# Encoder memory loaded once and transposed on chip, 20 slots for the weights, and recurrent input products in two halves

## The edit

The load of mem_n goes away. After the scores, 16 transposes of TensorE, four to a bank, turn mem_t into the layout of mem_n; ScalarE copies each bank into the high part, and VectorE subtracts for the low part. The slots over the memory's buffers are 5 instead of 6 and all join at tile 128. In rounds 1 to 6 of the mixer the next round's recurrent input product is done in two halves of four blocks, one ahead of the short branch's products and one behind them, and the engines' order is fitted to it; in the last round the recurrence's gate products come before the window's gates. The diff, cut to its core:

```diff
-MIXER = [("lru", 0)]
-for c in range(KC):
-    MIXER += ([("lru", c + 1)] if c < KC - 1 else []) + [("short", c), ("gates", c), ("lru_gates", c)]
+MIXER = [("lru", 0), ("lru", 1), ("short", 0), ("gates", 0), ("lru_gates", 0)]
+for c in range(1, KC - 1):
+    MIXER += [("lru_half", c + 1), ("short", c), ("lru", c + 1), ("gates", c), ("lru_gates", c)]
+MIXER += [("short", KC - 1), ("lru_gates", KC - 1), ("gates", KC - 1)]
 TW = KC * P
-MIXER_TILES = {"short": 3, "gates": 3, "lru": 1, "lru_gates": 0}
+MIXER_TILES = {"short": 3, "gates": 3, "lru": 1, "lru_half": 0, "lru_gates": 0}
 N_OF = {step: sum(MIXER_TILES[what] for what, _ in MIXER[:i]) for i, step in enumerate(MIXER)}
 N_SCO = 7 * KC
 N_LO = N_SCO + KC
...
 SLOTS = 12
 MORE = 3
-OVER_MEM = 6
+OVER_MEM = 5
 SINGLES = ([("x", 0), ("w", 0), ("x", 1), ("x", 2), ("x", 3)] + [("w", t) for t in range(1, 6)]
            + [("g", 0)] + [("w", t) for t in range(6, 18)] + [("g", 1)])
 N_SINGLE = sum(kind == "w" for kind, _ in SINGLES)
...
 LOADS = SINGLES + [("pair", t) for t in range(N_SINGLE, LAST_PAIR, 2)] + [("w", LAST_PAIR), ("w", LAST_PAIR + 1)]
-JOINS = {68: range(SLOTS, SLOTS + MORE), 114: (SLOTS + MORE, SLOTS + MORE + 1),
-         130: range(SLOTS + MORE + 2, SLOTS + MORE + OVER_MEM)}
+JOINS = {68: range(SLOTS, SLOTS + MORE), 128: range(SLOTS + MORE, SLOTS + MORE + OVER_MEM)}
 X_CHUNKS = 3
 X_STARTS = [0, 2, 4, 6, 7]
 X_ENDS = [2, 4, 6, 7, 8]
...
 B_LO_LAST = 6
 MERGED = ((0, 4), (4, 7), (7, 8))
 B_Q, B_QT = (7, 3), (0, 4, 1, 2, 5, 6, 7, 3)
-B_S, B_T = (0, 4, 1), (2, 5, 6)
+B_S, B_T, B_MN = (0, 4, 1), (2, 5, 0), (7, 3, 6, 4)
 B_Z = (7, 3, 0, 4, 1, 2, 5, 6)
 B_ATT, B_XO = (7, 3), (0, 4)
 B_G, B_U, B_UT = (5, 7), (6, 3), 1
...
         with ExitStack() as region:
             def t_mem(name, shape, dt=F32):
                 return region.enter_context(nc.sbuf_tensor(name, list(shape), dt))
-            mem_t = t_mem("mem_t", [P, KC, NM])
-            mem_n = t_mem("mem_n", [P, NM // P, D])
             mt_hi = t_mem("mt_hi", [P, KC, NM], F32R)
             mt_lo = t_mem("mt_lo", [P, KC, NM], F32R)
+            mem_t = t_mem("mem_t", [P, KC, NM])
             mn_hi = t_mem("mn_hi", [P, NM // P, D], F32R)
             mn_lo = t_mem("mn_lo", [P, NM // P, D], F32R)
         over_mem = later.enter_context(nc.sbuf_tensor("over_mem", [P, OVER_MEM, 2 * TW], F32))
...
             return ps[:, bank, 0:n * WIN].rearrange("p (k t) -> p k t", t=WIN)[:, :, tok]
-        MEM = ((mt_hi, mem_t, memt_loaded), (mn_hi, mem_n, memn_loaded))
-        MEM_LO = (mt_lo, mn_lo)
+        def memn_part(t, i):
+
+            return t[:, i % 2, i // 2 * HALF:(i // 2 + 1) * HALF]
         def half_mem(t, h):
             n = t.shape[1] // 2
...
         FREE = {SLOTS + i: (tile_done, n_lru(KC - 1) + 1) for i in range(MORE)}
-        FREE |= {SLOTS + MORE + i: w for i, w in enumerate(((memlo_ready, 2), (memlo_ready, 4), (scores_done, NG),
-                                                            (scores_done, NG), (z_done, KC), (z_done, KC)))}
+        FREE |= {SLOTS + MORE + i: w for i, w in enumerate(((scores_done, NG), (scores_done, NG), (mem_turned, 4),
+                                                            (z_done, KC), (z_done, KC)))}
         block = ctx.enter_context(nc.Block())
...
                 for j in range(3):
                     tile(N_OF[what, c] + j, ps[:, bank, j * WIN:(j + 1) * WIN], xw)
-            def lru_input(c):
-                if c >= 2:
-                    pe.wait_ge(u_ready, c - 1)
-                pe.wait_ge(lwlo_ready, c + 1)
-                for k in range(KC):
+            def lru_input(c, ks):
+                if ks[0] == 0:
+                    if c >= 2:
+                        pe.wait_ge(u_ready, c - 1)
+                    pe.wait_ge(lwlo_ready, c + 1)
+                for k in ks:
                     if c == 0 and k in X_STARTS:
                         pe.wait_ge(xlo_ready, X_STARTS.index(k) + 1)
                     w = slice(k * P, (k + 1) * P)
                     last = three(ps[:, B_IN[c % 2], :], (lw_hi[:, c % 2, w], lw_lo[:, c % 2, w]), (x_hi[:, k, :], x_lo[:, k, :]),
                                  k == 0, k == KC - 1)
-                last.then_inc(tile_done, 1)
+                if ks[-1] == KC - 1:
+                    last.then_inc(tile_done, 1)
             def lru_gates(c):
...
                 last.then_inc(gates_done, 1)
             for what, c in MIXER:
-                if what == "lru":
-                    lru_input(c)
+                if what == "lru_half":
+                    lru_input(c, range(KC // 2))
+                elif what == "lru":
+                    lru_input(c, range(KC) if c < 2 else range(KC // 2, KC))
                 elif what == "lru_gates":
                     lru_gates(c)
                 else:
...
                     last = three(ps[0:GR, B_S[g], 0:NM], (qt_hi[:, e, rows_g], qt_lo[:, e, rows_g]),
                                  (mt_hi[:, e, :], mt_lo[:, e, :]), e == 0, e == KC - 1)
                 last.then_inc(scores_done, 1)
+            for i, bank in enumerate(B_MN):
+                if bank == B_S[1]:
+                    pe.wait_ge(exp_ready, 2)
+                for j in range(4):
+                    last = nc.tensor.transpose(ps[:, bank, j * P:(j + 1) * P],
+                                               mem_t[:, i // 2 * 4 + j, i % 2 * P:(i % 2 + 1) * P], ident[:, :])
+                last.then_inc(mem_turned, 1)
             for g in range(NG):
                 pe.wait_ge(probs_ready, g + 1)
+                if B_T[g] == B_S[0]:
+                    pe.wait_ge(exp_ready, 1)
                 for m in range(NM // P):
                     last = nc.tensor.transpose(ps[:, B_T[g], m * GR:(m + 1) * GR], probs[0:GR, g, m * P:(m + 1) * P],
                                                ident[0:GR, 0:GR])
                 last.then_inc(probs_turned, 1)
-            pe.wait_ge(memlo_ready, 4)
             pe.wait_ge(ptlo_ready, NG)
             for e in range(KC):
+                if e in (0, 2):
+                    pe.wait_ge(mnlo_ready, 2 + e)
                 cols = slice(e * P, (e + 1) * P)
                 for m in range(NM // P):
                     last = three(ps[:, B_Z[e], 0:ROWS], (mn_hi[:, m, cols], mn_lo[:, m, cols]), (pt_hi[:, m, :], pt_lo[:, m, :]),
...
                 fn(decsq[:, :], dec[:, c % 2, :], ACT.Square).then_inc(decsq_ready, 1)
                 act.wait_ge(m2_ready, c + 1)
                 fn(mult[:, c % 2, :], mult[:, c % 2, :], ACT.Sqrt).then_inc(mult_ready, 1)
-                if c == KC - 1:
-                    act.wait_ge(y_read, 3 * KC)
             def first_tap(c):
...
             round_u(0)
             for c in range(KC):
-                if c < KC - 1:
-                    first_tap(c + 1)
+                if c == 0:
+                    first_tap(1)
                 read_short(c)
                 if c == 0:
                     split_gates(0)
                 if 0 < c < KC - 2:
                     split_lru(c + 2)
-                read_gates(c)
+                if 0 < c < KC - 1:
+                    first_tap(c + 1)
+                if c < KC - 1:
+                    read_gates(c)
                 if c == 0:
                     split_lru(2)
                 if c == 2:
...
                 lru_chain(c)
                 if c < KC - 1:
                     round_u(c + 1)
+            read_gates(KC - 1)
+            act.wait_ge(y_read, 3 * KC)
             fn(ge[:, :, :], ge[:, :, :], ACT.Gelu_apprx_tanh).then_inc(ge_ready, 1)
             act.wait_ge(merged_ready, len(MERGED))
             act.dma_start(mem_t[:, :, :], memt).then_inc(memt_loaded, 16)
-            act.dma_start(mem_n[:, :, :], memn).then_inc(memn_loaded, 16)
             def layer_norm(i):
...
             fn(scrap[:, :], ident[:, 0:1], ACT.Sqrt)
             layer_norm(0)
             fn(scrap[:, :], ident[:, 0:1], ACT.Exp)
-            for i, (hi, raw, here) in enumerate(MEM):
-                act.wait_ge(here, 16)
-                for h in range(2):
-                    fn(half_mem(hi, h), half_mem(raw, h), ACT.Copy).then_inc(memhi_ready, 1)
+            act.wait_ge(memt_loaded, 16)
+            for h in range(2):
+                fn(half_mem(mt_hi, h), half_mem(mem_t, h), ACT.Copy).then_inc(memhi_ready, 1)
             for k in range(2):
                 act.wait_ge(tile_done, N_Q + 4 * k + 4)
                 c0 = 0 if k else FOLD
...
                 act.wait_ge(negmax_ready, g + 1)
                 fn(probs[0:GR, g, :], ps[0:GR, B_S[g], 0:NM], ACT.Exp, bias=mx[0:GR, g:g + 1],
                    accum_out=sums[0:GR, g:g + 1]).then_inc(exp_ready, 1)
+            for i in range(4):
+                act.wait_ge(mem_turned, i + 1)
+                fn(memn_part(mn_hi, i), ps[:, B_MN[i], :], ACT.Copy).then_inc(mnhi_ready, 1)
             for g in range(NG):
                 act.wait_ge(probs_turned, g + 1)
```

(22 more changed lines are left out.)

## The computation

```python
def reference(x, mem, w_in, ...):   # x 512 x 1024, mem 256 x 1024
...
        proj = x @ w_in[l]
        lru_gate, lru_in, sc_b, sc_c, sc_h, g_lru, g_sc = jnp.split(proj, split_idx, axis=-1)
        u = causal_dwconv(lru_in, lru_conv_w[l]) + lru_conv_b[l]
        h = rg_lru(u, w_rgate[l], b_rgate[l], w_igate[l], b_igate[l], lru_lambda[l])
        y_lru = (jax.nn.gelu(lru_gate) * h) @ w_lru_out[l]
        y_sc = (sc_b * causal_dwconv(sc_c * sc_h, sc_conv_w[l])) @ w_sc_out[l]
...
        x = layer_norm(DN_ALPHA * x + merged @ w_mix_out[l], ln1_g[l], ln1_b[l])
        q = (x @ w_q[l]).reshape(bsz, s, N_XHEADS, XHEAD_DIM)
        k = (mem @ w_k[l]).reshape(bsz, n_mem, N_XHEADS, XHEAD_DIM)
        v = (mem @ w_v[l]).reshape(bsz, n_mem, N_XHEADS, XHEAD_DIM)
        scores = jnp.einsum('bshd,bmhd->bhsm', q, k).astype(jnp.float32) * (XHEAD_DIM ** -0.5)
        probs = jax.nn.softmax(scores, axis=-1).astype(v.dtype)
        att = jnp.einsum('bhsm,bmhd->bshd', probs, v).reshape(bsz, s, D_MODEL)
        x = layer_norm(DN_ALPHA * x + att @ w_xo[l], ln2_g[l], ln2_b[l])
        gate = causal_dwconv(x @ w_ffn_gate[l], ffn_conv_w[l]) + ffn_conv_b[l]
        ffn = (jax.nn.gelu(gate) * (x @ w_ffn_up[l])) @ w_ffn_down[l]
```

## Where the time went without the edit

| | before |
|---|---|
| time, median of 2 runs | 328.46 us (327.3 to 329.62) |
| profiled execution, its own time | 326.81 us |
| its span, slowest core | 325.0 us |
| spans of the 8 cores | 321.6 to 325.0 us |
| PE busy (TensorE, products) | 292.5 us, 90% |
| DVE busy (VectorE) | 143.8 us, 44% |
| ACT busy (ScalarE) | 129.9 us, 40% |
| moved by DMA | 102.73 MB, mean 316 GB/s |

### Profiler output for the unedited kernel

One profiled execution on the slowest core, in us unless ns is written; L12 is line 12 of the kernel. 1 busy time (PEld: TensorE's weight loads), 2 busy tenths in 40 slices (PEclk: granted clock), 3 DMA queues, 4 the chain that ended last, 5 costly groups with the idle time before them and its releaser, 6 DMA issues.

```text
span 325.0 us, 10049 instructions; the slowest of 8 cores (321.6 to 325.0 us)
## 1 busy us (share of the span) xinstructions
PE 292.5 (90%) x4536; PEld 244.9 (75%) x4536; DVE 143.8 (44%) x302; ACT 129.9 (40%) x240; POOL 12.8 (4%) x42
## 2 busy tenths in 40 slices
PE   8499889899996996999999898999999999998682
PEld 6278678788886786999999897899976568566251
DVE  2476456788876658671167224200533220220203
ACT  3434837777573766730128212202134230230310
POOL 0025000000000000000030000000200000000000
PEclk9999999999998998999999999999999999999998
DMA  7999999999999999999999999999999999999941
GB/s 190 287 325 330 327 341 338 290 345 327 343 335 323 341 331 344 337 336 337 328 340 344 312 340 331 336 330 342 341 335 342 336 337 326 336 317 321 332 167 32
DMA packets 16333, 102.73 MB, mean 316 GB/s; under 512 B 1826, under 2 KB 1954, under 8 KB 5539
## 3 DMA queue, kind: packets, MB, share of 16 engines
q1 hardware_dynamic: 16000, 100.00, 92.5%
q10 hardware_dynamic: 292, 2.11, 1.9%
HBM read 101.84 MB, written 0.26 MB: 314 GB/s over the span
## 4 chain that ended last, share of the span: by engine, by line
PE 77%; DMA 14%; issue 4%; DVE 2%; SPq 1%; ACT 1%; DVEq 0%
PE ps L555 32%; PE ps L561 13%; DMA ring<-in_stream 10%; PE ps L575 7%; PE ps L577 7%; PE ps L576 6%; PE ps L766 4%; DMA ring<-in_single 4%; PE ps L801 4%; PE ps L775 1%; SPq L527 1%; DVE lw_lo L1085 1%; PE ps L663 1%; ACT lw_hi L873 1%; PE ps L785 1%
## 5 line engine op out<-in xcount | busy, mean ns | idle before, releaser
L555 PE MATMUL ps<-xw,ring 128*64 128x68 f32 x1536 | 50.9, 228 | 7.8 <-issue 7.7
L555 PEld LDWEIGHTS ps<-xw,ring 128*64 128x64 f32 x1536 | 48.8, 141 | 11.4 <-issue 11.4
L555 PE MATMUL ps<-act,ring 128*64 128x68 f32 x1152 | 40.0, 225 | 2.8 <-DMA ring<-in_stream 1.6
L555 PEld LDWEIGHTS ps<-act,ring 128*64 128x64 f32 x1152 | 36.4, 137 | 6.3 <-issue 4.3
L575 PE MATMUL ps<-x_hi,lw_hi 128*128 128x512 f32 x64 | 25.5, 398 | 6.3 <-DVE x_lo L1085 3.3
L561 PE MATMUL ps<-act,ring 128*128 128x68 f32 x224 | 28.0, 278 | 0.0
L561 PEld LDWEIGHTS ps<-act,ring 128*128 128x128 f32 x224 | 26.1, 191 | 1.0
L577 PE MATMUL ps<-x_hi,lw_lo 128*128 128x512 f32 x64 | 25.1, 392 | 1.1 <-issue 1.1
L576 PE MATMUL ps<-x_lo,lw_hi 128*128 128x512 f32 x64 | 25.0, 391 | 0.0
L575 PEld LDWEIGHTS ps<-x_hi,lw_hi 128*128 128x128 f32 x64 | 12.0, 188 | 10.5 <-DVE x_lo L1085 4.1
L1117 DVE SCALAR_TENSOR_TENSOR u<-ps,par,u 128x511 f32<-128x511 f32 (+2 forms) x24 | 18.0, 749 | 2.7 <-ACT u L918 2.1
(11 more groups left out here) (223 smaller groups left out, 484.7 us busy)
## 6 DMA issues: line engine op xcount, KB each, us to landing
ring<-in_stream SPq DMA_DIRECT2D x61, 1024.0 KB, 29.2
over_mem<-in_stream SPq DMA_DIRECT2D x12, 1024.0 KB, 33.9
ring<-in_single SPq DMA_DIRECT2D x18, 512.0 KB, 18.8
more<-in_stream SPq DMA_DIRECT2D x9, 1024.0 KB, 31.7
ring<-in_xt SPq DMA_DIRECT2D x3, 512.0 KB, 7.6
ring<-in_gates SPq DMA_DIRECT2D x2, 512.0 KB, 19.1
mem_t<-in_memt ACTq DMA_DIRECT2D x1, 1024.0 KB, 12.3
mem_n<-in_memn ACTq DMA_DIRECT2D x1, 1024.0 KB, 18.1
```

The lines of the kernel that those rows point to most:

```text
L555: ins = mm(o[c:c + COLS], w[:, c:c + COLS], rhs, start=first, stop=last)
```

## Forecast, written ahead of the run

It took the loads to bound the kernel: 3.1 us less loading, about 1 us of TensorE delay showing beyond slack, 1 us gained in the mixer, sum -3.1 us, from 328.46 to 325.4 us, range 322.6 to 328.2 us.

## On the chip

Slower: a run takes 0.88% more time than it did.

The changed kernel is slower: its time is 1.0088 of the time before, with a 95% interval of 1.0058 to 1.0118, about 2.9 us. The kernel before took 328.09 us (median of 26 runs), the changed one 330.6 us. In 18 of the 29 runs of the changed kernel a die or single cores ran at a lower clock, and the time was 1.5% or more above that of its fastest run (the median of all 29 is 334.79 us); these runs are left out of the ratio, of the 330.6 us and of all that follows, and a repeat of the changed kernel, where 3 of 4 runs were of that kind, has no ratio. The profiled execution took 329.58 us, with a span of 327.7 us on its slowest core.

A forecast was written before the change was run, and what follows sets the result against it.

The forecast's parts named there:

- The loads set the end, and 1.05 MB less take 3.1 us off it: Kernel's end: removing in_memn's load at 334 GB/s takes 3.1 us off the path that sets the end.
- The attention costs TensorE about 3 us: Attention: some 1.5 us of new transposes plus 1.5 us of copies and subtractions make TensorE leave about 3 us later.
- The new order of the mixer saves TensorE 1 us: Mixer: two-half recurrent products take out idle time, 3.25 of 26 us; 1 us of it counted as gain.
- the way to the other side: Attention 5 us, mixer chain 4 us later: TensorE sets the end, 332.5 us; slower by over 2% had chance 0.02.
- 5 us of slack: From 282 us TensorE mostly waits, about 5 us slack; 6.1 us meet it, so about 1 us may show.
- One slot fewer does not matter: Load stream: one slot fewer costs nothing, since loads were issued 29.2 us before they landed.

The follow-up runs named there:

- the memory part alone: Kernel before with the memory loaded once and transposed, 20 slots, mixer in its old order; 0.9906 of the time before.
- the mixer's order alone: Kernel before with only the diff's edits of MIXER, lru_input and the engines' mixer loops, both memory loads and 21 slots kept; 0.9984 of the time before.

## Review

### Why the prediction was wrong

It foretold 325.4 us, 3.1 us faster. The kernel became 2.9 us slower. The main cause is the order of the last round in the mixer: with the recurrence's gate products ahead of the window's gate products, TensorE idles for 5.56 us, runs slow behind that and has the window's gate products left over (3.83 us), in a kernel in which the memory part had already used up its slack: with that part alone TensorE was busy for 28.3 to 29.9 us of the 30 us from 282 us on all cores. With only these two groups of products put back in their old order, the kernel took 0.9928 of the time before instead of 1.0088. With only this order added to the memory part, the ratio went from 0.9906 to 1.0045.

**"The loads set the end, and 1.05 MB less take 3.1 us off it": right as long as TensorE keeps up.** The memory part alone gained 3.1 us (0.9906). With the mixer's new order on top TensorE sets the end on every core: busy for 29.30 us or more of the 30 us from 282 us on, where seven of eight cores had shown 23.2 to 27.1 us before.

**"The attention costs TensorE about 3 us": right in the sum, wrong in the parts.** It was put together as 1.5 us of new transposes and 1.5 us of copies. Measured were 2.9 us: a wait that grew from 2.93 to 4.85 us, and z, which grew by 1.0 us in the mean since the clock fell behind the wait on all 8 cores instead of 3. How many cores it falls on varies, and some of this 1.0 us may be chance: with the memory part alone and the same wait it was 5 cores and 0.6 us, and with the mixer's order alone, without the longer wait, 5 cores too. The transposes took 1.91 us for 16, half the 3.8 us of the estimate. It had taken the 0.125 us of one instruction with 68 columns and scaled it by the columns; transposes of 128 columns follow each other every 0.11 us, no slower. On this the Trainium skill, page "TensorE: Matmul & The Clock Gate", section "Part 4: PE-mode transpose", gives about 390 ns for a 128 x 128 bf16 transpose in isolation and about 275 ns in a kernel. The trace agrees for the length of one, 0.272 us for each of these float32 ones; but they overlap, and 16 of them take 1.91 us.

**"The new order of the mixer saves TensorE 1 us": the step that failed.** It saw 3.25 us of 26 idle between 106 and 132 us and took it for time that a finer order gives back. All of it lies in the last round (0.51 and 2.74 us, inside the window's products), where the diff makes no halves. Where it makes them they do take idle time away, in the mean over the cores from 5.5 to 0.6 us between 44 us and the last round. But between 22 and 44 us TensorE now idles for 4.9 us instead of 1.4 us: the first half of the third round's recurrent product needs a weight tile that the diff moved behind three others in the stream, and the wait for it ended with its load and the copies from it. So, counting from 1, the rounded u of rounds 2 to 6 comes 2.2 to 3.6 us later than before, that of rounds 7 and 8 only 0.7 and 0.8 us earlier. The gain from the halves ends there. In the last round the diff then puts the window's gate products, which stood ahead of the recurrence's, behind the wait for the rounded u; TensorE idles there for 5.6 us instead of 3.4 us. The time from the last rounded u to the next stage grew from 6.8 to 9.2 us; with the window's gate products back ahead of the recurrence's it was 4.3 us. The diff showed this swap, and neither the sum nor the range priced it; the way to the other side spoke of 4 us in the mixer, but put them down to the halves.

**"5 us of slack": not on every core.** It was read on the slowest core of the profile. Core 1 of the same execution was busy for 29.30 us of 30 from 282 us and had none, and the time is that of the slowest core. Slack that all cores have hides another thing too: the clock. A line through the cores' spans against their mean clocks falls by 0.5 us for 0.01 of clock in the kernel before (312 pairs, from two chips), by 0.4 us with the mixer's order alone, by 1.6 us with the memory part alone and by 2.4 us in the changed one (88 pairs). So the cores come apart. In the changed kernel the slowest span is 3.8 us above the mean, in the kernel before 2.1 us, with the memory part alone 2.2 us, and with the last round's order added to it 4.2 us. The mean span in the changed kernel is 325.3 us; most of its loss is in the slowest core.

**"One slot fewer does not matter": as far as tested, right for the time,** though the queue did run dry: the DMA share between 211 and 246 us fell to 0.85 on the slowest core. With the same 20 slots and the window's gate products back ahead in the last round it was 1.00 on seven cores, so the loads waited for a TensorE that freed slots late. The 21st slot was not given back in any run. The memory part brought one more small wait that nothing foretold: near 269 us TensorE idles once for 0.6 to 1.6 us on all 8 cores, where before it didn't; what ended it the profile doesn't show.

What stays open: the last round's order adds 1.8 us to the mixer's end (9.2 against 7.4 us) and 4.6 us to the time (0.9906 to 1.0045, with intervals that leave it down to about 2.4 us by their widths taken together). The wider spread of the cores accounts for some 2 us of it; that the two add up to the whole is argued, not shown. And these ratios come from different chips: the kernel with the gates put first and the memory part alone ran on one, the memory part with the last round's order on a second, and the changed kernel was measured apart from both. How much the chips differ was not measured.

### What to carry to other kernels

When two resources are close, a change that eases one and delays the other is to be priced on every core, not on the slowest of a profile: the slack is that of the core with the least. Fill a wait before taking work out of it: where an engine waits for a chain at the end of a stage, what is independent of the chain belongs ahead of the wait. A wait also costs more than its length: behind the 5.56 us the recurrence's gate products took 2.8 us instead of 1.6 us, since the clock had fallen. And before idle time of a window is counted as a gain, look where in the window it lies and what ended it, and when a step moves ahead, see that its weights move ahead in the stream too.

### What the runs showed of the hardware

The clock behind a wait. After the changed kernel's 2.65 us of idle TensorE ahead of z, the granted clock over z was 0.78 on its slowest core: some of it at 1.2 GHz, the rest at 2.4 GHz, products of 0.42 us and of 0.28 us. It fell on all 8 cores there, and on 31 of 40 in the five profiles with this wait. With idle times of 1.38 and 0.87 us in the same place it fell on 3 of 8 in the kernel before and on 5 of 8 with the mixer's order alone. With the wait filled by ordinary products it fell on none, and z took 6.1 us everywhere. The Trainium skill, page "TensorE: Matmul & The Clock Gate", section "What's actually happening", says that "the default state is throttled, and activity releases the throttle"; the filled wait agrees, 6.1 against 7.6 us.

A float32 product of 128 x 128 by 128 columns was two instructions, one every 0.116 us (44 for 22 products, 5.11 us), a float32 transpose of the same size one instruction, one every 0.11 us (16 in 1.91 us with the length of the last). Each is recorded as some 0.27 us long, since they overlap. The 68-column instructions came every 0.125 us (224 in 28.0 us), so the number of columns from 68 to 128 made no difference.

Waits of TensorE for which the profile names no releaser. On the slowest core of the kernel before the mixer has six of more than 0.3 us behind its first 22 us, ending at 47.09, 63.98, 87.04, 103.66, 121.37 and 128.11 us. Each ends 1.3 to 1.4 us after a packet of 16 KB of the queue for instructions has been moved. In its last round 192 product instructions of 68 columns stand in a row, with such waits of 0.51 and 2.74 us; in the changed kernel, where six of 512 columns stand between two groups of 96, there is none there on any core. That the engine waits for its instructions is argued from this, not shown.
